# Attention of a decoder block: a computed order of its steps, alternating head kinds, and the next sequence's first group prepared earlier

### What is the reference?

```python
h = rms_norm(x, norm_mix_pre_g)
mq, mk, mv, dq, dk, dv, ga, gb = split(h @ w_in)
ya = moba_attention(mq, mk, mv)        # 8 heads of 64; own block of 256 and the top 3 earlier blocks
a = softmax(q1 @ k1.T / 8 + alibi) - lam * softmax(q2 @ k2.T / 8 + alibi)   # 4 heads, causal
yb = rms_norm(a @ dv, diff_subln_g, 1e-5) * (1 - lam_init)
merged = sigmoid(ga) * (ya @ w_branch_a) + sigmoid(gb) * (yb @ w_branch_b)
x = x + rms_norm(merged @ w_out, norm_mix_post_g)
h = rms_norm(x, norm_ffn_pre_g)
x = x + rms_norm((silu(h @ w_gate) * (h @ w_up)) @ w_down, norm_ffn_post_g)
```

### Which lines change?

The build-time model is replaced by a list scheduler with a queue for each kind of step, a plan for each sequence, and weighted sums that wait only for the v tiles that they read. Even groups are now differential heads, odd groups MoBA pairs, so the first group needs no block selection and the last is MoBA. In sequence 0 sixteen row buffers take all rows at once, and VectorE instead of ScalarE copies the transposes out. In sequence 1 the projections of group 0, its first map's row-maximum scores and their transposes are issued between the quarters of sequence 0's last eight down-projection tiles; GpSimd and SyncE load weights and bias rows for them there, and several buffers have been moved so that this can be. The steps take banks 6 and 7 of the accumulation memory. The mixing weights of the output projection are loaded before the end of attention.

```diff
+    return g % 2 == 0
+
+
+def head_slot(g):
+
+    return 4 + g // 2 if is_diff(g) else g // 2
+
+
 class Unit:
 
...
+def early_steps():
+
+
+    slots = [[] for _ in range(32)]
+    passes = [proj(kind, 0, c) for c in range(4) for kind in "qk"] + [proj("v", 0, c) for c in range(4)]
+    for i, steps in enumerate(passes):
+        slots[i if i < 8 else 2 * i - 8] += steps
+    for half, lo, hi in ((0, 5, 13), (1, 14, 30)):
+        steps = guard(0, 0, range(8 * half, 8 * half + 8))
+        for i, st in enumerate(steps):
+            slots[lo + (hi - lo) * i // len(steps)].append(st)
+        slots[hi].append(("nm", 0, 0, half))
+        slots[hi + 1].append(("mt", 0, 0, half))
+    return slots
+
+
+EARLY_SLOTS = early_steps()
+EARLY = [st for slot in EARLY_SLOTS for st in slot]
...
+        if kind == "gi":
+            return [("ks", step[1]), ("q", step[1], step[3]), ("bias", step[1])]
+        if kind == "gm":
+            return [("gi",) + step[1:]]
+        if kind == "gr":
+            _, g, a, qt, pc = step
+            out = [("q", g, qt // 4), ("k", g, qt // 4)]
+            if not is_diff(g) and qt >= 8:
+                out += [("gm", g, a, 2), ("gm", g, a, 3)]
+            if qt % 8 == 0 and pc == 0 and g >= 1:
+                out.append(("nm", g - 1, a, qt // 8))
+            return out + ([("bias", g)] if a == 0 and qt == 0 else [])
+        if kind == "mt":
+            return [("nm",) + step[1:]]
+        if kind == "yt":
...
+    def queues(self):
+        done = self.done
+        qs = {name: [] for name in ("nx", "nt", "hs", "proj", "gate", "gr", "yt", "qk", "pv")}
+        for g in range(8):
+            done["wsl", g] = 0.0
+        if self.first:
+            qs["nx"] = [(-99, ("nx", r)) for r in range(16)]
+            qs["nt"] = [(-99, ("nt", r)) for r in range(16)]
+            qs["hs"] = [(2 * n, ("hs", n)) for n in range(8)]
+            done["wsl", 0], done["wsl", 1], done["bias", 0], done["bias", 1] = 16.0, 30.0, 28.0, 60.0
+            qs["proj"] += [(-8, st) for c in range(4) for kind in "qkv" for st in proj(kind, 0, c)]
+        else:
+            done["wsl", 1], done["bias", 0], done["bias", 1] = 8.0, 0.0, 4.0
...
+            if g >= 1:
+                qk = [st for c in range(4) for kind in "qk" for st in proj(kind, g, c)]
+                qs["proj"] += spread(qk, at + 0.5, at + 29.85)
+                qs["proj"] += spread([st for c in range(4) for st in proj("v", g, c)], at + 29.85, at + 66.71)
+            if not is_diff(g):
...
+    def rank(self, name, step, late):
+
+        if step[0] == "mt":
+            return 100
+        if name == "nt":
+            return 90
+        if name == "qk":
+            return late + (50 if self.busy["act"] - self.pe < self.ACT_LEAD else 5)
+        if name == "gr":
+            return late + (35 if self.busy["dve"] - self.pe < self.DVE_LEAD else 3.2)
+        return late + 40 if name == "pv" else late + 30 if name in ("gate", "yt") else 0.88 * late + 10
...
+    def run(self):
+        qs = self.queues()
+        i = 0
+        while any(qs.values()) or self.later:
+            while self.beside(qs, i):
+                pass
+            found = []
+            for name, queue in qs.items():
+                if name in ("nx", "hs") or not queue:
+                    continue
+                at, step = queue[0]
+                if name == "qk" and step[1] > i + AHEAD:
+                    continue
+                t, late = self.start(step), i - at
+                if t is None or (name == "proj" and late < -self.PROJ_EARLY):
+                    continue
+                if name in ("gr", "gate", "yt") and late < -self.OTHER_EARLY:
+                    continue
+                found.append((t, name, late, step))
+            if not found:
+                if not any(qs.values()):
+                    continue
+                self.place(qs["hs"].pop(0)[1])
+                continue
+            now = [f for f in found if f[0] <= self.pe + self.READY]
+            if now:
+                name = max(now, key=lambda f: self.rank(f[1], f[3], f[2]))[1]
+            else:
+                name = min(found, key=lambda f: (f[0], -f[2]))[1]
+            step = qs[name].pop(0)[1]
+            self.place(step)
+            if name == "pv":
                 i += 1
-            m.place(kind, what)
-        else:
-            m.place(*queues[name].pop(0)[1])
-    return m
-
-
-MODEL = schedule()
...
+def ffn_order(half, early):
 
 
     out = [("o2", 15)] if half == 0 else []
@@ -394,10 +478,20 @@
             out.append(("nx", 8 * half + (it - 6) // 4))
         if it >= 9 and (it - 9) % 4 == 0 and (it - 9) // 4 < 8:
             out.append(("nt", 8 * half + (it - 9) // 4))
-    return out + [("dn", 8 * half + t) for t in range(8)]
-
-
-FFN = ffn_order(0) + ffn_order(1)
+    if early:
+        out.append(("es", 0))
+    for t in range(8):
+        for piece in range(4):
+            out.append(("dn", 8 * half + t, piece))
+            if early:
+                out += [("early", st) for st in EARLY_SLOTS[4 * t + piece]]
+            if piece == 1 and t >= 1:
+                out.append(("do", 8 * half + t - 1))
+    return out + [("do", 8 * half + 7)]
+
+
+def ffn_steps(early):
+    return ffn_order(0, False) + ffn_order(1, early)
...
+
+    XFIRST = XIN + TST
+    ar.reset(work - 8 * T * 2)
+    XFIRST += [ar.alloc("xfirst", [128, D], F32) for _ in range(8)]
+    ar.reset(wm_mark)
+    XFIRST += [ar.alloc("xfirst", [128, D], F32) for _ in range(3)]
+    ar.reset(wo_mark)
+    HNF = [ar.alloc("hn_first", [128, D], BF16) for _ in range(2)]
...
+            if seq >= 1 and u.ch < 2 and u.first:
+                down_read(e, seq, 14 + u.ch % 2)
+            if u.first and chs >= 2:
+                e.wait_ge(s_fin, chs - 1)
+            e.wait_ge(s_exp, us + 1)
+            begun = not u.first
+            for j, (col, q0, nq) in enumerate(u.parts):
...
+                elif seq >= 1 and bank == 5:
+                    down_read(e, seq, 15)
+                elif seq >= 1:
+                    transposed(e, s_trc, seq, 8 + bank)
+            if kind in ("q", "k"):
+                _, _, c, part = step
+                if part == 0:
+                    if g == 0 and seq == 0:
+                        emptied(e, 0, ("nt", 4 * c + 3))
+                    elif g == 0:
+                        transposed(e, s_trc, seq, 4 * c + 3)
...
                     block_sum(seq + 1, what // 2)
+                elif kind == "es":
+                    e.wait_ge(s_gu, 176 * (seq + 1))
+                    e.wait_ge(s_act, 88 * (seq + 1))
+                    e.wait_ge(s_hn, 16 * (seq + 2))
+                    first_constants()
+                    e.wait_ge(s_vv1, 12 * (seq + 1) + 5)
+                elif kind == "early" and what[0] == "nm":
+                    negated_maxima(seq + 1, what)
+                elif kind == "early" and is_pass(what):
+                    empty_pass(seq + 1, what)
...
-                    e.wait_ge(s_dn, 16 * seq)
-                    merge_weights(0)
-                    merge_weights(1)
-                if g >= 6:
-                    diff_outputs(seq, g - 2)
+            e.wait_ge(s_dn, 16 * seq)
+            group_weights(1)
+            next_weights(seq, 2)
+            e.wait_ge(s_ac, 32 * (seq + 1))
+            diff_outputs(seq, 0)
+            next_weights(seq, 3)
+            next_weights(seq, 4)
+            diff_outputs(seq, 2)
+            next_weights(seq, 5)
+            next_weights(seq, 6)
+            diff_outputs(seq, 4)
+            next_weights(seq, 7)
+            for hf in range(2):
+                e.dma_start(out=woT[:, 4 * hf:4 * hf + 4, :], in_=w_out_r[:, 4 * hf:4 * hf + 4, :]).then_inc(s_wo, 16)
+            merge_weights(0)
+            merge_weights(1)
             diff_outputs(seq, 6)
...
             e.dma_start(out=XIN[i % 3][:], in_=src[seq, k * 128:(k + 1) * 128, :]).then_inc(s_x[i % 3], 16)
 
-        load_rows("n", 0, 0)
-        e.dma_start(out=GA[:], in_=g_pre.partition_broadcast(128)).then_inc(s_ga, 16)
-        e.dma_start(out=ident[:], in_=c_ident).then_inc(s_const, 16)
-        for k in range(1, 5):
-            load_rows("n", 0, k)
-        e.dma_start(out=negtri[:], in_=c_negtri).then_inc(s_const, 16)
+        first_rows(0)
+        e.dma_start(out=GAF[:], in_=g_pre.partition_broadcast(128)).then_inc(s_ga, 16)
+        e.dma_start(out=ident[:], in_=c_ident).then_inc(s_ident, 16)
+        for k in range(1, 6):
+            first_rows(k)
+        e.dma_start(out=negtri[:], in_=c_negtri).then_inc(s_negtri, 16)
+        bias_rows(0, 0)
+        for k in range(6, 16):
+            first_rows(k)
+        e.dma_start(out=lamt[:], in_=lamv.partition_broadcast(128)).then_inc(s_lamt, 16)
         for seq in range(nseq):
...
@@ -1405,11 +1621,18 @@
                 for k in range(10):
                     if k < 8:
                         load_rows("f", seq, 8 * half + k)
```

(201 more changed lines are left out.)

861 lines of the change are left out of this document (414 added, 447 removed).

### What does the profiler show before the change?

The page is one execution under the profiler, slowest core; times in us unless marked ns, Lnnn a source line. Parts: engine busy times, 40 slices in busy tenths (PEclk is TensorE's granted clock), DMA queues, the critical chain, the costliest instruction groups (busy, mean ns, idle before and its releaser), DMA issues.

```text
span 2807.5 us, 58411 instructions; the slowest of 8 cores (2785.8 to 2807.5 us)
## 1 busy us (share of the span) xinstructions
PE 2622.0 (93%) x19134; PEld 1492.3 (53%) x19360; DVE 1477.1 (53%) x2874; ACT 1406.7 (50%) x2910; POOL 276.1 (10%) x358
## 2 busy tenths in 40 slices
PE   3799999998899999999988999999989999999998
PEld 2366666777444444444444666777664444444443
DVE  4677777778234833233227777777743374222112
ACT  5367667777523854135124766777772264112111
POOL 0000011112210011001000001011121101100100
PEclk8699999999999999999998999999989999999998
DMA  7111041102332797456411114110034348854522
GB/s 163 12 13 28 11 40 17 18 6 32 57 38 39 239 162 120 113 113 109 89 54 13 32 18 40 18 18 6 2 50 61 34 165 174 115 103 97 76 45 83
DMA packets 229001, 184.09 MB, mean 66 GB/s; under 512 B 107818, under 2 KB 198444, under 8 KB 228716
## 3 DMA queue, kind: packets, MB, share of 16 engines
q0 software_dynamic: 199712, 87.05, 25.5%
q1 hardware_dynamic: 29004, 93.29, 10.6%
HBM read 233.52 MB, written 33.55 MB: 95 GB/s over the span
## 4 chain that ended last, share of the span: by engine, by line
PE 85%; DVE 4%; issue 4%; DMA 3%; ACT 3%; SPq 0%; DVEq 0%; ACTq 0%; POOL 0%; POOLq 0%
PE ps L881 21%; PE ps L894 11%; PE ps L797 9%; PE ps L710 8%; PE ps L826 8%; PE ps L759 8%; PE ps L734 6%; PE ps L843 4%; PE ps L766 4%; PE ps L855 2%; DVE pmax L1169 2%; PE ps L713 1%; PE ps L800 1%; DMA qk<-mrow 1%; DMA xin<-x 1%
## 5 line engine op out<-in xcount | busy, mean ns | idle before, releaser
L1169 DVE TENSOR_REDUCE pmax<-ps 128x1 f32<-128x512 f32 (+3 forms) x1280 | 739.6, 607 | 217.0 <-PE ps L797 138.5
L953 ACT ACTIVATE pbf<-ps 128x512 bf16<-128x512 f32 (+1 forms) x1152 | 617.5, 572 | 215.3 <-PE ps L710 152.5
L881 PE MATMUL ps<-reg,wgu 128*128 128x512 bf16 x2756 | 611.6, 380 | 3.8 <-DMA wgu<-w_up 0.6
L797 PE MATMUL ps<-qk,qk 80*128 80x512 bf16 (+3 forms) x1280 | 437.1, 359 | 37.8 <-DVE pmax L1169 18.0
L710 PE MATMUL ps<-qk,qk 82*128 82x256 bf16 (+1 forms) x2304 | 449.9, 272 | 11.4 <-DMA qk<-mrow 11.4
L881 PEld LDWEIGHTS ps<-reg,wgu 128*128 128x128 bf16 x2816 | 275.1, 98 | 329.6 <-issue 10.3
L734 PE MATMUL ps<-vv,pbf 128*128 128x65 bf16 (+1 forms) x4352 | 386.8, 209 | 21.2 <-ACT pbf L953 16.2
L734 PEld LDWEIGHTS ps<-vv,pbf 128*128 128x128 bf16 x4352 | 296.8, 99 | 84.2 <-issue 38.5
L1229 DVE TENSOR_TENSOR actT<-ps,sg 128x512 bf16<-128x512 f32 x176 | 121.8, 692 | 406.2 <-PE ps L881 391.7
L894 PE MATMUL ps<-Wd,actT 128*128 128x512 bf16 x1380 | 313.2, 388 | 6.5 <-DVE actT L1229 4.9
L759 PE MATMUL ps<-reg,wsl 128*128 128x512 bf16 x932 | 281.3, 395 | 25.6 <-DVE ind L1097 8.1
(11 more groups left out here) (104 smaller groups left out, 2470.2 us busy)
## 6 DMA issues: line engine op xcount, KB each, us to landing
xin<-x SPq DMA_DIRECT2D x58, 512.0 KB, 4.3
wgu<-w_gate POOLq DMA_DIRECT2D x44, 512.0 KB, 7.1
wgu<-w_up POOLq DMA_DIRECT2D x44, 512.0 KB, 9.0
x1s<-tst SPq DMA_DIRECT2D x32, 512.0 KB, 3.1
xin<-x1s SPq DMA_DIRECT2D x32, 512.0 KB, 4.8
y<-tst SPq DMA_DIRECT2D x32, 512.0 KB, 3.1
wsl<-w_in POOLq DMA_DIRECT2D x48, 256.0 KB, 6.5
Wd<-w_down POOLq DMA_DIRECT2D x22, 512.0 KB, 10.6
```

Source lines behind the costliest of these rows:

```text
L797: ins = e.matmul(ps[:, bank, 0:k1 - 512 * pc], lhsT=q[0:80, b * 128:(b + 1) * 128], rhs=kx[0:80, 512 * pc:k1], start=True, stop=not diagonal)
L881: ins = e.matmul(ps[:, b0 + up, :], lhsT=wg[:, kc, w0:w0 + 128], rhs=h2T[:, kc, cs], start=(kc == 0), stop=(kc == 7))
L953: e.activation(out=PBF[us % NPB][:, 0:w], in_=ps[:, us % 3, 0:w], func=AF.Exp).then_inc(s_exp, 1)
L1169: e.tensor_reduce(out=pmax[a][:, b, pc:pc + 1], in_=ps[:, bank, 0:nk], axis=AX.X, op=ALU.max).then_inc(s_edve, 1)
```

### How long did it take before?

| What | Before |
|---|---|
| three timed runs | 2810.16, 2902.15 and 3159.3 us (median 2902.15) |
| profiled execution: span of the slowest core | 2807.5 us |
| spans of all cores in it | 2785.8 to 2807.5 us |
| mean granted TensorE clock of that core | 0.967 |
| TensorE busy | 2622.0 us (93%) |
| VectorE, ScalarE, GpSimd busy | 1477.1, 1406.7, 276.1 us |

### Faster or slower?

The kernel now needs 0.80% more time.

The changed kernel took 2829.4, 2831.5 and 2833.4 us (median 2831.5 us), the kernel before 2807.8 and 2810.2 us beside it (median 2809.0 us); the ratio is 1.0080, 95% interval 1.0051 to 1.0109. It is slower by 0.8%, about 22 us. (In some executions of either kernel one die runs at a lower clock and takes longer; they are left out of every median, difference and ratio here.) The profiled execution took 2833.4 us, with a span of 2831.6 us on its slowest core.

A forecast was written before the change was run, and what follows sets the result against it. TensorE was taken to bound the kernel, so time could come only from its gaps and lower-clock stretches. Terms: 45 + 27 + 14 + 20 - 10 = 96 us off 2810 us; predicted 2715 us, range 2660 to 2795 us.

The forecast's parts named there:

- Attention, 20 us forecast from alternating head kinds: Inside attention, both sequences: about 58 us idle over 1100 us; alternating kinds evens VectorE and ScalarE load, 20 us off.
- Prologue, 45 us forecast: First 140 us: sixteen buffers, VectorE copies and attention starting before all projections are done return about 45 us.
- Between the sequences, 27 us forecast: 1400 to 1520 us: 17.5 us idle, some 13 us clock loss; preparing the group inside the dense part hides 27 us.
- 10 us of new stalls: Down-projection: early steps share VectorE and ScalarE with its row norms, costing some 10 us.
- End of attention, 14 us forecast: Each sequence loses 10.1 us idle, 4.5 us by clock; a last MoBA group saves about half, 14 us for both.
- The forecast's own way to the other side: Misjudged arrivals, above all row maxima: attention's 58 us idle doubles, dense part stalls 40 us, about 2830 us; no separate chance.

### Why was the prediction wrong?

The forecast was 2715 us, 96 us saved; the kernel took 2831.5 us, about 22 us more than before. The main cause of the measured outcome: transfers of the row maxima, 2 KB each, which the scores of a group need, were caught behind GpSimd's loads of weights. TensorE waited 43.7 us for them on the slowest core, 11.4 us before (medians of the cores 32.4 and 10.3 us), and in groups 1 to 6 of the eight the cores were at the lower clock, 0.50, for 18.8 and 13.6 us in the two sequences, before for 10.2 and 6.8 us. With GpSimd's loads of a later group's projection weights held back until the maxima have landed, and nothing else changed, the kernel took 2794.2 us, 0.58% faster than before instead of 0.80% slower, the wait was 12.7 us, and the time at 0.50 in these groups went to nothing.

Term by term:

- **Attention, 20 us forecast from alternating head kinds.** This is the step that failed. Groups 1 to 6 became 17.5 and 14.1 us longer in the two sequences (medians of the cores). The step looked only at how evenly VectorE and ScalarE would be loaded, and not at when other work is released. With alternation GpSimd finishes a differential group's outputs first and sends weights right behind them, 3.4 to 3.9 us ahead of maxima of the MoBA group that runs (9.8 us before at the place shown). The build-time model counts 3.6 us from the emptied maxima to usable rows; 11.5 us were measured from issue to use. Without the collision these groups take 463.1 and 461.8 us, as before (464.2 and 461.5): the 20 us are not there either. Under the new scheduler the order of kinds does matter: with the loads held back in both, four differential and then four MoBA groups took 2824.9 us against 2794.2 us with alternation. But the old order left little to win: four of its groups, stretches of 75 to 80 us on the slowest core, had 3.6 to 4.2 us idle each.
- **Prologue, 45 us forecast.** The first scores came 12.2 us earlier, and group 0 took 8.7 us longer: 3.5 us in all. The 8.7 us are not work that moved there, for group 0 now has fewer projections and maximum scores than before. It is a differential group now, whose weighted sums are wider (128x129 instead of 128x65); on core 0 before and core 1 after they took, in group 0 of sequence 0:

```profile
L734 PE MATMUL ps<-vv,pbf 128*128 128x65 bf16 x265 | 20.1, 197 | 0.0
...
L854 PE MATMUL ps<-vv,pbf 128*128 128x129 bf16 x265 | 27.2, 226 | 1.3 <-DVE dY L1340 0.5 <-ACT pbf L1138 0.4 <-DVE dY L1353 0.2
```

  That is 7.1 us more, and TensorE's idle time in the group grew from 6.2 to 11.5 us (medians). The forecast also counted idle time without asking what the faster loading would push aside. Sixteen row loads at once delayed the first weights, issued by 3.5 us, to 42.6 us, and TensorE waited 20.0 us for them. With rows 6 to 15 held until the weights were there, the kernel took 2810.6 us, 21 us less.
- **Between the sequences, 27 us forecast, less 10 us of new stalls.** Here mechanism and size were about right. The gap of 42.7 us went to nothing, the feed-forward part grew by 34.4 us and group 0 of sequence 1 shrank by 5.3 us: 13.6 us, with the stalls in it, against 17 us. Most of that gap had been work, and the work came along. In the last 119 us of the feed-forward part of the changed kernel the moved projections (lines 884 and 891) and maximum scores (928, 931) are busy as follows (line, engine, shapes, count, busy us, mean ns, idle before):

```profile
L884 PE MATMUL ps<-reg,wsl 128*128 128x512 bf16 x64 | 15.1, 379 | 0.0
L928 PE MATMUL ps<-qk,qk 80*128 80x512 bf16 (+3 forms) x40 | 11.9, 348 | 4.1 <-ACT qk L1113 2.9 <-ACT mrow L1121 1.2
L891 PE MATMUL ps<-wsl,reg 128*128 128x128 bf16 x128 | 7.8, 219 | 0.0
L931 PE MATMUL ps<-ident,negtri 128*128 128x128 bf16 x16 | 3.5, 219 | 0.0
```

  The idle time before these steps is 4.1 us, and 3.7 us follow at the start of attention where the first reduction stands behind a row output of VectorE: 8 us of new stalls, where 10 us had been forecast.
- **End of attention, 14 us forecast.** The median gained 2.1 and 2.3 us. The chain of a differential group is gone, and so is part of its work (weighted sums of 21.9 us instead of 31.2 us on the same two cores, much of which group 0 now has), but the last MoBA group still waits for its maxima and runs at low clock, in some cores for long. All eight cores took 63 to 64 us at both places before; after, most took 61 us, but four of sixteen took 71 to 73 us, among them the slowest core. In a kernel with both remedies named above, holding back the feed-forward weights too took the wait for the first map's rows in that group to zero and left the time (2774.2 against 2771.3 us), so what keeps the clock low there is open.

The forecast's own way to the other side was that the new order misjudges when results arrive, above all row maxima that go through a DMA, and ends at about 2830 us. That named the right place. The time was luck: it had attention's idle time grow by 58 us and the dense part stall by 40 us, where the idle time grew by about 25 us in attention and 6 us in sequence 0's dense part (sums of stage medians), and the other terms brought about 21 us instead of 76. Its chance was too small: nothing in the forecast tested it, though the trace before already showed 11.4 us of this wait, 2.2 us of it at a place where weights were loading (365 to 371 us).

With both added waits, weights behind the maxima and later rows behind the first weights, the kernel took 2771.3 us, 1.4% faster than before. So 60 of the 116 us between forecast and result were these two. The rest is mostly over-counting: attention 20 us, the prologue 21 us (with both waits it and group 0 gain 23.9 us of the 45), and the end of attention, where the low clock stays.

### What carries over to other kernels?

A small transfer on which the next matmuls depend should be checked against every large load that may be in flight when it is issued, whichever queue that load is on; a load with time to spare can wait for the small transfer's semaphore, which took one line here and was worth 37 us. When loads are issued earlier or deeper, ask what is now queued beside them: sixteen rows at once made the first projections wait 20 us for their weights. Count idle time as gain only after taking out the work that moves along, and compare stage by stage with a table over all cores, since a clock dip on one core, worth 10 us in the last group here, hides as much as such a change gains. When the order of unlike steps changes, first take out what each place gains or loses by the swap alone: group 0 got 7 us more of weighted sums.

### What did the runs show of the hardware that was not expected?

Two 2 KB transfers took 2.7 us from issue to use at the end of attention, where no packet of GpSimd's queue moved, and up to 11.5 us on the same core beside weight loads in 256-byte packets. The Trainium skill, page "DMA: Bandwidth & Descriptors", section "Queues, rings and completion order", says that each DMA engine goes round between the queues that have work, a packet at a time; by that a small transfer would soon get its turn. The trace shows no such turn: no packet of the other queue started for 6.0 us after its issue, against 1.3 us with GpSimd's queue empty. Whether the transfer already waited in the engines, where page and trace would differ, or was held up ahead of them was not tried.

The granted clock of TensorE stayed at its lower level (0.50 is 1.2 GHz, 1.00 is 2.4 GHz) for about 34 us in one core, in the last 25 of which the engine was fully busy, and for about 10 us in another at the same place of the same execution. Slices of 5 us of the changed kernel, last group of sequence 0, first on the slowest core and then on core 1 (busy us of TensorE, clock, DMA share, GB/s):

```profile
695.00:700.00 5.00, 3.88 (x47) 1.00 1.03 125
700.00:705.00 5.00, 1.65 (x6) 0.50 1.26 145
...
725.00:730.00 5.00, 5.00 (x41) 0.50 0.00 0
730.00:735.00 5.00, 5.00 (x42) 0.58 0.00 0
...
680.00:685.00 5.00, 2.79 (x11) 0.50 1.46 197
685.00:690.00 5.00, 4.77 (x39) 0.59 0.48 64
690.00:695.00 5.00, 4.98 (x62) 1.00 0.02 4
```

In the slowest core TensorE had 3.88 and 1.65 us of work in the two slices around the fall, in core 1 2.79 us in the slice of its fall; the first then ran at 0.50 until about 734 us. In the whole last group the lower level lasted 40.9 us on the slowest core and 20.4 us on core 1. At half speed the difference of 20.5 us costs some 10 us, an estimate from these two figures; the group took 71.4 us on the one and 61.0 us on the other, and their waits for maxima (6.6 and 4.9 us) differ by less than 2 us.
